# A decoder layer on eight cores: fourteen weight loads that wait for the load two ahead of each

## Chip, cores and metric

The kernel is one program on the 8 cores of one Trainium2 chip. Every core has its own engines (TensorE for matmuls, VectorE, ScalarE, GpSimd, SyncE for issuing transfers), its own SBUF and 16 DMA engines. The cores exchange nothing while the kernel runs. The time is in microseconds (us) on the device, from the slowest of the eight cores; the median of several runs is quoted.

## What is computed

A hybrid decoder layer in float32: 256 tokens, model width 2048, depth 1. Cut to what matters:

```python
h = rms(x, norm_g)
proj = h @ w_in                       # queries, keys, values, gates, indexer, merge gates
q_n = rms(heads(nq)); kc, vc = compress(nkc), compress(nvc)
o_nsa = nsa_mixer(...) * silu(nz)     # compressed, selected and window branches
o_dsa = dsa_mixer(...) * silu(dz)     # indexer, top-k keys, attention
y = sigmoid(mg_nsa) * (o_nsa @ w_up_nsa) + sigmoid(mg_dsa) * (o_dsa @ w_up_dsa)
x = x + y @ w_out
x = x + (p @ w_ple_proj) * sigmoid(rms(x, ple_norm_g) @ w_ple_gate)
```

## The kernel before

Each core owns 64 of the 256 tokens and one half of the model's columns; cores 0 and 1 share the first tokens, and so on. A core therefore reads nearly all of the weights of its half: 147 MB, each byte once. All arithmetic on them is small beside that, since the stationary side of a matmul has only the 64 own tokens (two column halves side by side).

The weights come as one stream of 143 chunks of 1 MB (128 partitions by 2048 floats) into `ring`, a buffer of 14 slots (`RING`, line 73). `BLOCKS` (lines 64 to 66) gives the order: the input projections, with the key blocks and the compression among them; the merge gates mg1 to mg3 (chunks 73 to 96), beside which the attention runs; the up projections un0, ud0, un1, ud1 (97 to 112); the output projection out0, out1 (113 to 128); ple (129); and the gate in two column blocks, ga (130 to 137) and gb (138 to 142). From chunk 2 to chunk 127 the chunks come in pairs, one transfer of 2 MB for an even chunk and the one behind it (`PAIRED`, line 74): load 100 is chunks 100 and 101, load 126 is 126 and 127. Chunks 128 and 129 are single loads of 1 MB, the eight of ga have 768 KB, the first three of gb 512 KB and its last two 256 KB (`LOADS`, line 75).

All these loads are issued by SyncE (SP) in one loop (lines 293 to 299), in order. `landed[slot]` counts up by 16 when a load has fully arrived (16 engines, one each); `LANDING` (line 88) holds for every chunk the semaphore and the count that say so. `chunk_used` counts the chunks that TensorE is done with (in `own`, line 892). Before a load of n chunks from chunk c, SP waits until c + n - 14 chunks are used, which frees its slots:

```python
if c + n > RING:
    sp.wait_ge(chunk_used, c + n - RING)
```

For a pair that means that chunk c - 13 has been used. TensorE waits for each chunk in `chunk` (line 863), multiplies it in `own` (line 888 is the matmul) and goes on to the next. In the up and output projections a pair of chunks takes 16 matmul records; VectorE merges the results (line 819) and adds the residual (line 830). At the end ScalarE applies the gate's tanh (line 576), VectorE finishes g_t (lines 853 and 856), and SP and ScalarE store the core's 256 KB of output (lines 304 and 579).

Of the kernel before, what the change touches and what calls it, by code (L numbers as in the profile page):

```python
# [66 lines left out]
START, END = {}, {}  # L67
# [4 lines left out]
N_COMMON = START["out0"] - 1  # L72
RING = 14
PAIRED = range(2, N_COMMON + 16, 2)
LOADS = [(c, 2 if c in PAIRED else 1) for c in range(N_CHUNKS) if c - 1 not in PAIRED]


def _landings():

    count, of = [0] * RING, {}  # L80
    for first, n in LOADS:
        count[first % RING] += 1
        for c in range(first, first + n):
            of[c] = (first % RING, 16 * count[first % RING])
    return of


LANDING = _landings()
# [28 lines left out]
def build(nc, x_t, vec_d, p_t, w2_d, w_small, w_stream, w_gate, w_ple, out):  # L117
# [5 lines left out]
    def sem(name):  # L123
        return ctx.enter_context(nc.semaphore(name))

    with ctx:
# [120 lines left out]
        landed = [sem(f"landed{s}") for s in range(RING)]  # L247
# [41 lines left out]
        @block.sync  # L289
        def _(sp):  # L290
            for c in range(2):
                sp.dma_start(hT[:, 8 * c:8 * c + 8, :], x_t[c].rearrange("p (k t) -> p k t", t=T)).then_inc(x_in[c], 16)
            for c, n in LOADS:
                if c + n > RING:

                    sp.wait_ge(chunk_used, c + n - RING)
                src, slot = sources[c], c % RING
                dst = ring[:, slot:slot + 2, :].rearrange("p c n -> p (c n)") if n == 2 else ring[:, slot, 0:src.shape[-1]]
                sp.dma_start(dst, src).then_inc(landed[slot], 16)

            for n, name, half in ((0, "ga", 0), (0, "ga", 1), (1, "gb", 0)):
                cols = GATES[name][0]
                sp.wait_ge(out_ready, n + 1)
                sp.dma_start(out[:, half * N + cols.start:half * N + cols.stop],
                             g_t[half * OWN:(half + 1) * OWN, cols]).then_inc(stored, 16)
            sp.wait_ge(stored, 64)
# [88 lines left out]
        def _(act):  # L395
# [178 lines left out]
            for name, (cols, _) in GATES.items():  # L574
                act.wait_ge(chunk_used, END[name])
                s.activation(g_t[:, cols], acc[bank_of(name)][:, 0:cols.stop - cols.start], ACT.Tanh, scale=half_rstd[:, 0:1]).then_inc(g_tanh, 1)
# [6 lines left out]
        def _(dve):  # L583
# [267 lines left out]
            for n, (cols, _) in enumerate(GATES.values()):  # L851
                dve.wait_ge(g_tanh, n + 1)
                v.scalar_tensor_tensor(out=g_t[:, cols], in0=g_t[:, cols], scalar=1.0, in1=ple[:, cols], op0=ALU.add,
                                       op1=ALU.mult).then_inc(g_step, 1)
                dve.wait_ge(g_step, n + 1)
                v.tensor_tensor(g_t[:, cols], g_t[:, cols], x2[:, 0, cols], ALU.add).then_inc(out_ready, 1)
# [400 lines left out]
```

## Time and profile before

| | |
|---|---|
| median of 3 runs | 445.65 us (445.24 to 446.64) |
| the profiled execution | 445.37 us |
| its span on the slowest core (6) | 443.6 us |
| spans of the eight cores | 440.8 to 443.6 us |
| TensorE busy | 386.9 us (87%) |
| VectorE, ScalarE, GpSimd busy | 112.2, 87.3, 20.7 us |
| the 16 DMA engines busy with SP's queue | 97.2% of the span |
| read from memory | 146.99 MB, 332 GB/s over the span |

Busy time of TensorE is not TensorE at its peak, since matmuls are pipelined. The page cuts the span into 40 slices of 11.09 us; a digit 9 means nine tenths or more. A DMA's time to landing runs from its issue to the semaphore and so holds all that is queued ahead of it.

### The profile page before, as it was taken

The numbers are of one execution on the slowest core, as the hardware profiler recorded it, in microseconds if no ns is written. First come the engines' busy times: TensorE is split into PE (matmuls) and PEld (weight loads), VectorE is DVE, ScalarE is ACT, GpSimd is POOL, SyncE is SP. The second block draws the span as 40 slices with busy tenths as digits, with TensorE's granted clock in tenths as the row PEclk, the third lists the DMA queues.
The fourth block names the chain that finished last, engine by engine and source line by source line (L and its number), as shares of the span: only waits on it lengthen the run. The fifth ranks groups of instructions, "written<-read, shape, count | busy, mean of one in ns | idle before, by whom it ended". The sixth has DMA issues, their size and how long they took to land.

```text
span 443.6 us, 4620 instructions; the slowest of 8 cores (440.8 to 443.6 us)
## 1 busy us (share of the span) xinstructions
PE 386.9 (87%) x1965; PEld 195.8 (44%) x1965; DVE 112.2 (25%) x231; ACT 87.3 (20%) x151; POOL 20.7 (5%) x49
## 2 busy tenths in 40 slices
PE   0699999969999999999999999999985758766966
PEld 0694332228843885238735854344421213222323
DVE  3915104724204221025214411331300101010101
ACT  3704011024123112123215213321200000000000
POOL 3001001000006001001010010000000000000010
PEclk9999888877888888888999999999999999899899
DMA  8999999999999999999999999999999999999993
GB/s 247 338 332 338 340 331 344 344 350 344 340 340 337 343 337 344 346 341 344 346 334 347 337 341 340 338 343 344 338 343 344 343 350 344 340 343 334 340 324 114
DMA packets 12581, 147.55 MB, mean 333 GB/s; under 512 B 1552, under 2 KB 1936, under 8 KB 3856
## 3 DMA queue, kind: packets, MB, share of 16 engines
q1 hardware_dynamic: 12048, 146.84, 97.2%
q10 hardware_dynamic: 512, 0.42, 0.3%
q8 instruction: 15, 0.25, 0.2%
q14 instruction: 6, 0.05, 0.0%
HBM read 146.99 MB, written 0.26 MB: 332 GB/s over the span
## 4 chain that ended last, share of the span: by engine, by line
PE 54%; DMA 32%; DVE 6%; issue 4%; ACT 3%; POOL 0%; DVEq 0%; ACTq 0%
DMA ring<-in_w_stream 25%; PE acc L888 22%; PE acc L907 8%; PE acc L909 7%; PE acc L908 7%; DMA ring<-in_w_gate 5%; PE acc L943 2%; PE acc L923 2%; PE aux_s L1060 2%; DMA vec<-in_vec 2%; ACT prob L543 1%; DVE x_own L604 1%; DVE w_lo L723 1%; ACT w_hi L426 1%; PE aux_t L958 1%
## 5 line engine op out<-in xcount | busy, mean ns | idle before, releaser
L888 PE MATMUL acc<-ring,h_own 128*64 128x512 f32 x576 | 146.1, 653 | 3.2 <-DMA ring<-in_w_stream 3.2
L888 PEld LDWEIGHTS acc<-ring,h_own 128*64 128x64 f32 x576 | 40.6, 146 | 85.7 <-issue 78.2
L907 PE MATMUL acc<-w_hi,hT_hi 128*128 128x512 f32 x128 | 54.3, 424 | 2.5 <-DVE w_lo L723 2.5
L723 DVE TENSOR_TENSOR w_lo<-ring,w_hi 128x2048 fp32r<-128x2048 f32 x16 | 37.6, 2348 | 74.6 <-ACT w_hi L426 74.6
L909 PE MATMUL acc<-w_lo,hT_hi 128*128 128x512 f32 x128 | 53.7, 420 | 0.0
L908 PE MATMUL acc<-w_hi,hT_lo 128*128 128x512 f32 x128 | 53.6, 418 | 0.0
L888 PE MATMUL acc<-ring,yT 128*64 128x512 f32 x128 | 32.8, 657 | 13.1 <-DMA ring<-in_w_stream 13.1
L888 PE MATMUL acc<-ring,oT 128*64 128x512 f32 x128 | 31.0, 626 | 13.4 <-DMA ring<-in_w_stream 13.4
L426 ACT ACTIVATE w_hi<-ring 128x2048 fp32r<-128x2048 f32 x16 | 30.6, 1912 | 52.9 <-PE acc L909 33.3
L907 PEld LDWEIGHTS acc<-w_hi,hT_hi 128*128 128x128 f32 x128 | 26.6, 208 | 11.8 <-issue 6.4
L908 PEld LDWEIGHTS acc<-w_hi,hT_lo 128*128 128x128 f32 x128 | 26.7, 209 | 5.4
L909 PEld LDWEIGHTS acc<-w_lo,hT_hi 128*128 128x128 f32 x128 | 26.5, 207 | 5.6
L943 PE MATMUL acc<-ring,hT 128*128 128x64 f32 x64 | 14.2, 423 | 15.1 <-DMA ring<-in_w_small 14.5
L888 PEld LDWEIGHTS acc<-ring,yT 128*64 128x64 f32 x128 | 9.3, 148 | 33.8 <-DMA ring<-in_w_stream 17.4
L888 PEld LDWEIGHTS acc<-ring,oT 128*64 128x64 f32 x128 | 8.8, 143 | 34.7 <-DMA ring<-in_w_stream 19.6
L943 PEld LDWEIGHTS acc<-ring,hT 128*128 128x128 f32 x64 | 13.8, 332 | 15.3 <-DMA ring<-in_w_small 14.5
L888 PE MATMUL acc<-ring,x2T 128*64 128x384 f32 (+1 forms) x128 | 16.2, 387 | 4.9 <-DMA ring<-in_w_gate 4.6
L819 DVE SCALAR_TENSOR_TENSOR mg_t<-mg_t,acc 128x512 f32<-128x512 f32 x4 | 2.8, 688 | 44.4 <-PE acc L888 44.4
L888 PEld LDWEIGHTS acc<-ring,x2T 128*64 128x64 f32 x128 | 7.5, 136 | 12.9 <-DMA ring<-in_w_gate 7.1
L404 ACT ACTIVATE yT<-aux_t 128x512 f32<-128x512 f32 x2 | 1.2, 597 | 50.0 <-PE aux_t L932 50.0
L830 DVE TENSOR_SCALAR x<-acc 128x512 f32<-128x512 f32 x2 | 1.4, 692 | 37.9 <-PE acc L888 37.9
L371 POOL TENSOR_TENSOR xf<-kvT,vec 128x240 f32<-128x240 f32 x8 | 7.5, 971 | 55.5 <-ACT kvT L404 55.5
(192 smaller groups left out, 245.9 us busy)
## 6 DMA issues: line engine op xcount, KB each, us to landing
ring<-in_w_stream SPq DMA_DIRECT2D x63, 2048.0 KB, 31.3
ring<-in_w_gate SPq DMA_DIRECT2D x8, 768.0 KB, 34.6
hT<-in_x_t SPq DMA_DIRECT2D x2, 1024.0 KB, 8.3
ring<-in_w_stream SPq DMA_DIRECT2D x2, 1024.0 KB, 26.9
ring<-in_w_gate SPq DMA_DIRECT2D x3, 512.0 KB, 24.6
ring<-in_w_ple SPq DMA_DIRECT2D x1, 1024.0 KB, 38.2
ring<-in_w_small SPq DMA_DIRECT2D x1, 832.0 KB, 12.8
ring<-in_w_gate SPq DMA_DIRECT2D x2, 256.0 KB, 22.9
```

Source lines behind the costliest of these rows:

```text
L371: g.tensor_tensor(xf[:, kv, l0:l0 + CSTR, grp * NC:(grp + 1) * NC], view[:, :, half:half + NC], vec[:, at:at + CSTR].unsqueeze(2).to_broad ...
L426: s.activation(w_hi[:, i % HI, :], ring[:, c % RING, :], ACT.Copy).then_inc(w_rounded, 1)
L543: s.activation(prob[:, br, :], prob[:, br, :], ACT.Exp, bias=neg_mx[:, br:br + 1], accum_out=rowsum[:, br + 1 if br < 2 else 3:br + 2 if b ...
L604: v.scalar_tensor_tensor(out=x_own[:, kts, :], in0=src, scalar=one, in1=x_own[:, kts, :], op0=ALU.mult, op1=ALU.add).then_inc(x_picked if ...
L723: v.tensor_tensor(w_lo[slot][:, :], ring[:, slot, :], w_hi[:, i % HI, :].bitcast(F32), ALU.subtract).then_inc(w_split, 1)
L888: e = mm.matmul(o[half * OWN:(half + 1) * OWN, 0:width], src[:, kt, :], w[:, (2 * k + half) * width:(2 * k + half + 1) * width], start=(kt ...
L907: mm.matmul(o[t][:, :], high, w_hi[:, i % HI, cols], start=(kt == 0), stop=False)
L908: mm.matmul(o[t][:, :], low, w_hi[:, i % HI, cols], start=False, stop=False)
L909: e = mm.matmul(o[t][:, :], high, w_lo[slot][:, cols], start=False, stop=(kt == KD - 1))
L923: e = mm.matmul(o[tile * NBP:(tile + 1) * NBP, 0:HID], xf[:, kv, pos, :], w[:, k * HID:(k + 1) * HID], start=(pos < 4), stop=(pos >= CLEN ...
L943: mm.matmul(o[:, t * ID:(t + 1) * ID], hT[:, kt, t * P:(t + 1) * P], w[:, kt * SMALL:kt * SMALL + ID], start=(kt == 0), stop=(kt == KD - 1))
L1060: e = mm.matmul(aux[b][half * OWN:(half + 1) * OWN, out_cols], stationary[:, half * OWN:(half + 1) * OWN], moving[half], start=starts[0], ...
```

## The change

SP gets a second wait ahead of fourteen of its loads, those of 100, 102, ..., 126. Load c is issued only when load c - 4, the second one before it, has landed. The loads before 100 and from 128 on keep the one wait that they had. The other engines' programs, the buffers, the transfers and their order are the same.

```diff
+PACED = range(START["un0"] + 3, N_COMMON + 16, 2)
...
                 if c + n > RING:
                     sp.wait_ge(chunk_used, c + n - RING)
+                if c in PACED:
+                    sp.wait_ge(landed[(c - 4) % RING], LANDING[c - 4][1])
                 src, slot = sources[c], c % RING
...
                 sp.dma_start(dst, src).then_inc(landed[slot], 16)
```

`START["un0"]` is 97 and `N_COMMON` 112, so `PACED` is range(100, 128, 2).

## Rows read from the trace of the kernel before

**Rows 1.** The page's first line: the span of the slowest core and of all.

```profile
span 443.6 us, 4620 instructions; the slowest of 8 cores (440.8 to 443.6 us)
```

**Rows 2.** The page's 40 slices, and SP's queue (packets, MB, share of 16 engines).

```profile
PEclk9999888877888888888999999999999999899899
DMA  8999999999999999999999999999999999999993
GB/s 247 338 332 338 340 331 344 344 350 344 340 340 337 343 337 344 346 341 344 346 334 347 337 341 340 338 343 344 338 343 344 343 350 344 340 343 334 340 324 114
...
q1 hardware_dynamic: 12048, 146.84, 97.2%
```

**Rows 3.** The chain that ended last, its late part: start us, us, what.

```profile
328.36 37.62 DMA ring<-in_w_stream
...
369.73 39.72 DMA ring<-in_w_stream
...
438.02 1.99 PE acc L888 x32
```

**Rows 4.** The ring's waiters from 300 to 440 us; TensorE in time order.

```profile
  DMA ring<-in_w_stream: 26.5, 14
...
329.94 3.65 PE L888 MATMUL acc<-ring,oT 128*64 128x512 f32 x16 [1.61 <-DMA ring<-in_w_stream]
...
360.58 3.65 PE L888 MATMUL acc<-ring,oT 128*64 128x512 f32 x16 [2.82 <-DMA ring<-in_w_stream]
...
366.03 1.94 PE L888 MATMUL acc<-ring,oT 128*64 128x512 f32 x8 [1.80 <-DMA ring<-in_w_stream]
...
371.97 1.94 PE L888 MATMUL acc<-ring,yT 128*64 128x512 f32 x8 [1.41 <-DMA ring<-in_w_stream]
...
378.89 5.35 PE L888 MATMUL acc<-ring,yT 128*64 128x512 f32 x16 [2.53 <-DMA ring<-in_w_stream]
...
397.37 3.23 PE L888 MATMUL acc<-ring,yT 128*64 128x512 f32 x14 [1.67 <-DMA ring<-in_w_stream]
...
409.49 7.07 PE L888 MATMUL acc<-ring,yT 128*64 128x512 f32 x24 [2.59 <-DMA ring<-in_w_stream]
```

**Rows 5.** SP's issues: start us, us; then all gate loads, ns min/median/max.

```profile
298.57 0.33 SPq L299 DMA_DIRECT2D ring<-in_w_stream  x1
...
369.73 0.33 SPq L299 DMA_DIRECT2D ring<-in_w_stream  x1
...
L299 SPq DMA_DIRECT2D ring<-in_w_gate x13: 327/1657/6092, 382.3 to 416.6; - x13
```

**Rows 6.** Windows to the end: us, busy by engine, clock, DMA share, GB/s.

```profile
93.46:443.60 350.14, 311.75 (x1601) 159.45 (x1601) 73.12 (x128) 64.92 (x111) 14.35 (x23) 0.92 0.98 334
329.93:443.60 113.67, 80.22 (x418) 28.33 (x418) 10.00 (x18) 2.91 (x6) 1.15 (x4) 0.95 0.93 318
397.37:443.60 46.23, 33.47 (x202) 13.36 (x202) 4.47 (x9) 1.72 (x4) 1.15 (x4) 0.96 0.84 279
409.49:443.60 34.11, 25.58 (x166) 10.82 (x166) 3.78 (x8) 1.72 (x4) 1.15 (x4) 0.95 0.78 260
```

**Rows 7.** The same view, the last transfers by the microsecond.

```profile
433.00:434.00 1.00, 0.71 (x8) 0.05 (x2) 0.00 (x0) 0.00 (x0) 0.00 (x0) 1.00 0.72 256
434.00:435.00 1.00, 1.00 (x8) 0.44 (x8) 0.00 (x0) 0.00 (x0) 0.00 (x0) 1.00 0.56 223
435.00:436.00 1.00, 0.89 (x12) 0.45 (x10) 0.00 (x0) 0.43 (x1) 0.00 (x0) 1.00 0.39 156
436.00:437.00 1.00, 0.89 (x17) 0.65 (x14) 0.71 (x2) 0.15 (x1) 0.00 (x0) 1.00 0.23 90
437.00:438.00 1.00, 0.88 (x16) 0.63 (x12) 0.41 (x1) 0.00 (x0) 0.00 (x0) 1.00 0.16 64
```

**Rows 8.** The stores at the end: count, KB each, median us from issue to landing.

```profile
out_cols<-g_t SPq DMA_DIRECT2D x2, 96.0 KB, 2.2
out_cols<-g_t SPq DMA_DIRECT2D x1, 32.0 KB, 1.8
```

## The prediction, made before the changed kernel was run

> **What bounds the kernel now.** I read four views in this order. First the spans of the cores: all eight lie within 440.8 to 443.6 us, so no core and no die is a case of its own [rows 1]. Then the slices of the page: the 16 DMA engines are busy in nine tenths of every slice but the first and the last, at 330 to 350 GB/s, and one queue, SP's, carries 146.84 of 147.55 MB [rows 2]. Third, the chain that ended last: from 328 us on it is made of ring transfers with short matmuls between [rows 3]. So the stream of weights sets the end, and every byte moved later, or every DMA engine left idle, counts. Fourth, TensorE in the stretch that the change touches: it stops fourteen times for a 2 MB load between 322 and 410 us, 26.5 us in all, and gets one each 6.12 us ((409.49 - 329.94) / 13, or 343 GB/s); it needs 3.65 us for most of them and 5.35 us for the slowest shown, at 378.89, in the slice from 377 to 388 us whose mean grant is 0.8. Both are below 6.12, so TensorE follows the transfers [rows 2, 4].
>
> **How deep SP's queue is now.** SP issues load c when chunk c - 13 has been used. Load 100 is issued at 298.57 us and is used at 329.94; load 126 is issued at 369.73, just after TensorE's work on the pair 112, and used at 409.49 [rows 3, 4, 5]. So at the issue of 126 the loads 114 to 124 are still on their way: six, with 126 seven.
>
> **How far the engines lie apart.** A load has landed when the slowest of its 16 engines is done, so bytes moved beyond the landed loads measure the mean lead over the slowest. I compare what is still to be moved by the list of loads with what the windows up to the end still move. After load 100: 13 x 2.097 MB, plus 10.49 MB from 128 on (2 x 1.049, 8 x 0.786, 3 x 0.524, 2 x 0.262), plus 0.26 MB of output, is 38.01 MB; moved after 329.93 us are 318 GB/s x 113.67 us = 36.15 MB. The difference, 1.86 MB, is 5.4 us at 343 GB/s. In the same way it is 6.0 us at 397.37 (load 122) and 5.5 at 409.49 (126), but only about 2.2 us (plus or minus 0.5) at 93.46 (load 24) [rows 6]. I take 5.5 us. It holds the time from last byte to waiting engine, which the tail shows to be small: bytes fall away from 433 us on in steps (256, 223, 156, 90, 64 GB/s), and some still move in the last us before the last load is seen at 438.02 [rows 7]. So about 1 us of the 5.5 is signal and 4.5 are real lead. The same rows show that slow engines speed up when others stop: 343 GB/s on 16 engines is 21.4 each, 223 / (0.56 x 16) is 24.9, 156 / (0.39 x 16) is 25.0. Their limit is what they share. Here the Trainium skill agrees (HBM Reference, Specifications): a core streaming alone gets well above its share of the pair's memory.
>
> **The change, part by part.**
> 1. *Fourteen waits added on SP, loads 100 to 126.* Each holds c until c - 4 has landed. Load 98 has no recorded wait; counting 6.12 back from 100 gives 323.8, and 317.7 for 96. Load 100 is thus issued at 317.7 instead of 298.57, 102 at 323.8, 104 at 329.94, and so on to 126 at 397.37 instead of 369.73 [rows 4, 5]. The landing is later than the use of chunk c - 13 every time (by 19 to 28 us), so the new wait always decides; the instructions themselves cost SP nothing that anyone waits for. TensorE, ScalarE and VectorE get no new wait.
> 2. *Cover of each wait.* When c is issued, c - 2 is on its way: 6.12 us of work for the slowest engine, and nothing behind it. The slowest engine goes on without a gap if new data start within 6.12 us. Nearest rows for the restart: an issue takes 0.33 us on SP, and a whole small store, issue to landing, 1.8 us (32 KB) to 2.2 us (96 KB) [rows 5, 8]. So the restart lies between 0.33 and 1.8 us; I take 1.2, nearer to the whole store, as the load's first reads have that path. The slowest engine is covered at any of these. A mean engine, 5.5 us ahead at the signal, has 0.6 us of load c - 2 left: it stands idle for 0.6 us (0 to 1.2 by the two ends). If leads spread evenly from 1 to 10 us, the part above 6.1 - 1.2 = 4.9 is cut, a mean of (10 - 4.9)^2 / (2 x 9) = 1.4 us, once; from then on nobody is further ahead than 4.9 us, and little is left to cut.
> 3. *What the idle engines cost.* Nothing, as far as the others take up their share, which the tail showed up to 25.0 / 21.4 = 1.17 times: one engine in seven may stand still. If nobody took it up, 1.4 us of transfer would be lost, but that need not delay the slowest engine either, as its queue is never empty. I take 0 (bounds 0 and 1.4).
> 4. *What is queued behind on SP.* The load 128, ple and the thirteen gate loads now come after 126's wait. Before, they went out one by one up to 416.6, the gate loads with issues of 0.33 us to 6.1 us, in the median 1.66 [rows 5]; now 128, ple and 130 to about 135 go at about 398 in one go, the rest as before. In front of them lie 124 and 126, 12 us. Eight issues at 0.33 us are 2.6 us, at the median of 1.66 some 13 us, yet the first of them, 128, needs only its own. I take 0; a gap there would show as a hole near 409.
> 5. *The end.* Against 343 GB/s, the five stretches from 433 to 438 us lack 87 + 120 + 187 + 253 + 279 = 926 KB, 2.7 us of transfer; 1 us of it is signal, 1.7 us is lead [rows 7]. That is all that an even finish could win. A lead cut from 4.5 to about 3.1 at 409 us (4.5 - 1.4) grows again over the last 29 us, where nothing is paced: from load 24 to load 100 it grew 3.2 us in 236 us, so by 0.4. The tail's 1.7 us shrink in proportion to 3.5 / 4.5, by 0.4 us; I take 0.5. After 438.02 nothing changes: 5.6 us of matmuls, gate and store [rows 3, 8].
>
> Sum: 445.37 us of the profiled execution (span 443.6 and 1.8 around it), 0 for 1 to 4, -0.5 for 5: 444.9. The median of the runs is 445.65, 0.3 above, so 445.1.
>
> A rule that speaks against the change: the Trainium skill (DMA: Bandwidth & Descriptors, Rules for kernel authors) says to issue early and wait late, so that the fixed cost of a DMA is hidden. As a mechanism here: each of the 14 loads would show a whole small transfer, 1.8 to 2.2 us [rows 8], 25 to 31 us in all, 471 to 476 us. It would need a queue that is empty at every issue, but 6.12 us of load c - 2 lie in it. I give it 1 in 100.
>
> **The rivals.**
> - *Even engines* (faster): if a few slow engines hold each landing back and the rest all sit far ahead, the waits hold the many, and the few get their share. The even taper over 4 us speaks for less; the growth of the lead from 2.2 to 5.5 us, which looks like engines that are always slower, speaks for it. With the lead down to one us, 1.5 of the 1.7 us go: 444.1.
> - *Starved queue* (slower): the lead is no fixed ranking but changes hands from load to load, and the deep queue averages it out. Landings do scatter: 5.45 us (360.58 to 366.03) to 6.92 us (371.97 to 378.89) [rows 4]. Place: SP line 299, each time that the signal of c - 4 finds engines with less than the restart time left of c - 2. It decides as soon as the mean lead stays above 4.9 us in the paced stretch and the freed share isn't taken up. Price: 1.4 us at the first waits and some 0.1 us of scatter in each of 14 loads, 2.8 us, less the 0.5 of part 5: 447.9. The far end, 0.6 us unrecovered at each wait (8 us, 453), would need 5.5 us of pure signal time, against which the bytes moved up to 438 speak.
> - *A hole behind 126*: part 4 fails, the late issues of the gate loads leave the engines empty for a us or two near 409: about 447.
> - *That the waits never bind* is excluded by part 1: the landings are 19 to 28 us later than the issues now.
>
> **How the numbers follow.** Forecast (waits bind, transfers stay saturated, lead cut a little) 0.52 at 445.1, own range 444.2 to 446.2; even engines 0.25 at 444.1; starved queue 0.20 at 447.9; hole 0.02; the rule 0.01. The range runs from 443.6 (even engines with the whole 1.7 us and the scatter of the runs, 0.4) to 447.9, where it takes in about half of the starved case: 8 in 10 and a little more. A measurement here can tell about 0.3%, 1.3 us: 444.3 to 447.0 is the same. Faster: 0.25 and 0.03 of the forecast, 0.28. Slower: 0.20 + 0.02 + 0.01 = 0.23. Same: 0.49.
>
> **What would show it.** The issues of 100 to 126 come 6.1 us apart, each at a landing, and issue to landing falls from 39 to about 12 us. The DMA share from 320 to 410 us stays at 0.97 or more; at 0.95 or below with landings more than 6.2 us apart the queue is starved. The lead, worked out as above, is 4 to 4.5 us at load 126 instead of 5.5 (with the signal's one); at 3 or less the even engines have it. The lack from 433 us on is 2.2 instead of 2.7 us. Load 126 is used at 409 plus or minus 1 us, and no hole follows. Wrong I am if landings in the paced stretch shift against 6.12 by more than 0.1 us, either way: fourteen of them are 1.4 us.

## The result, and the profile after

The changed kernel takes 446.92 us in the median (446.19 to 448.52) where the kernel before takes 445.63 us: ratio 1.0029, interval 1.0020 to 1.0039. It is slower by 1.3 us. The forecast was 445.1 us, slightly faster. Repeated on another chip (e9 below) the ratio is 1.0018 (1.0005 to 1.0031), so the size is 0.2 to 0.3%.

The first lines of the page of the changed kernel, to be read against [rows 1, 2]:

```profile
span 445.9 us, 4634 instructions; the slowest of 8 cores (440.5 to 445.9 us)
...
PEclk9999899889898997999999999999999889889999
DMA  7999999999999999999999999999899999999994
GB/s 217 332 338 337 338 334 342 340 335 341 335 340 344 345 344 344 342 342 346 335 347 350 338 344 342 345 344 345 294 332 335 345 338 337 346 341 344 328 332 138
...
q1 hardware_dynamic: 12048, 146.84, 96.9%
```

The slice from 312 to 323 us has fallen to 294 GB/s; it is the one in which the first paced load is issued. The cores have come apart too: 440.5 to 445.9 us instead of 440.8 to 443.6 (over many executions, below, the distance is 3.9 us instead of 2.9). The last slice but one and the last move more than before, since the stream ends later and more steeply.

SP's issues (start us, us), against [rows 5]:

```profile
318.28 0.34 SPq L304 DMA_DIRECT2D ring<-in_w_stream  x1
323.50 0.33 SPq L304 DMA_DIRECT2D ring<-in_w_stream  x1
328.38 0.33 SPq L304 DMA_DIRECT2D ring<-in_w_stream  x1
...
391.06 0.33 SPq L304 DMA_DIRECT2D ring<-in_w_stream  x1
397.94 0.80 SPq L304 DMA_DIRECT2D ring<-in_w_stream  x2
398.80 0.58 SPq L304 DMA_DIRECT2D ring<-in_w_ple  x1
```

Load 100 goes out at 318.28 us (before: 298.57), 126 at 397.94 (before: 369.73), each at a landing; 128, ple and the gate loads follow within a few us. So every wait decides. The chain that ended last (start us, us, what) now steps from landing to issue to landing, against [rows 3]:

```profile
335.35 12.35 DMA ring<-in_w_stream
...
397.94 11.11 DMA ring<-in_w_stream
...
409.10 4.97 PE acc L893 x23
414.06 26.22 DMA ring<-in_w_gate
...
440.33 1.99 PE acc L893 x32
```

From issue to landing a load takes 11 to 13 us instead of 38 to 40. Load 126 is used at 409.10, where it was used at 409.49; no hole opens behind it. The last load is seen at 440.33 us instead of 438.02.

The windows (us, busy by engine, clock, DMA share, GB/s) show the hole by the microsecond:

```profile
316.00:317.00 1.00, 1.00 (x6) 0.29 (x4) 0.00 (x0) 0.00 (x0) 0.00 (x0) 1.00 0.90 295
317.00:318.00 1.00, 1.00 (x14) 0.60 (x12) 0.00 (x0) 0.00 (x0) 0.00 (x0) 1.00 0.70 295
318.00:319.00 1.00, 1.00 (x22) 0.83 (x18) 0.00 (x0) 0.00 (x0) 0.00 (x0) 1.00 0.41 164
319.00:320.00 1.00, 1.00 (x10) 0.49 (x10) 0.51 (x2) 0.00 (x0) 0.00 (x0) 1.00 1.07 229
320.00:321.00 1.00, 1.00 (x6) 0.14 (x2) 0.93 (x4) 0.00 (x0) 0.00 (x0) 1.00 0.68 180
321.00:322.00 1.00, 1.00 (x6) 0.40 (x6) 0.07 (x1) 0.34 (x2) 0.00 (x0) 1.00 0.65 262
```

Against 343 GB/s these six lack 48 + 48 + 179 + 114 + 163 + 81 = 633 KB, 1.85 us of transfer on core 6. Engines stand idle before the issue at 318.28, and the rate is still low in the third us behind it. The same view of the tail, against [rows 7]:

```profile
437.00:438.00 1.00, 0.11 (x4) 0.12 (x4) 0.18 (x1) 0.58 (x1) 0.00 (x0) 1.00 0.87 342
438.00:439.00 1.00, 1.00 (x16) 0.76 (x16) 0.93 (x2) 0.00 (x0) 0.00 (x0) 1.00 0.38 150
439.00:440.00 1.00, 0.92 (x17) 0.85 (x16) 0.00 (x0) 0.00 (x0) 0.00 (x0) 1.00 0.16 61
440.00:440.33 0.33, 0.18 (x5) 0.00 (x1) 0.00 (x0) 0.00 (x0) 0.00 (x0) 1.00 0.42 109
```

The transfers run at the full rate to 438 us and end within two us: they lack 193 + 282 + 77 = 552 KB, 1.6 us, against 2.7 before. The tail is 1.1 us shorter, more than the 0.5 forecast.

**Where the time went, over all cores.** One core's trace holds accidents (core 6 had already moved 0.5 MB less by 100 us, 324 against 329 GB/s, before any paced load). So I took the mean rate of all eight cores in three stretches, kernel before against kernel after: 314 to 324 us, 341.6 against 321.8 GB/s; 324 to 340 us, 342.6 against 323.4; 340 to 400 us, 344.0 against 339.6. In transfer time at 343 GB/s that is 0.6, 0.9 and 0.8 us lost, 2.3 us together. Only in the first stretch is the mean DMA share down (0.92 instead of 1.00); in the other two it is 0.99 and 1.00, so 1.7 of the 2.3 us are a lower rate of engines that are recorded as busy. The tail gave back 1.1 us: in the 7 us up to the last landing the cores lack 1.5 us of transfer in the mean instead of 2.6. The mean span rose by 1.6 us (442.2 to 443.8). The lead of the engines, worked out as in the forecast but as a mean over all cores and the loads 100 to 126, fell from 3.9 us to 2.4 us (good to about 0.2 us). The stretch from 340 to 400 us on core 5, before and after:

```profile
340.00:400.00 60.00, 42.81 (x200) 14.13 (x198) 5.24 (x9) 1.20 (x2) 0.00 (x0) 0.91 1.00 343
340.00:400.00 60.00, 43.10 (x204) 14.39 (x203) 5.07 (x9) 1.19 (x2) 0.00 (x0) 0.94 1.00 339
```

Each of these figures is from one execution. Over the 14 executions of the changed kernel the mean core takes 443.5 us, the slowest 445.3 and the distance between the first and the last core is 3.9 us; over 21 of the kernel before on a chip of about the same speed (e1 to e4) it is 442.8, 444.2 and 2.9 us. So only 0.7 us of the loss is in the mean core, and some 0.4 us is cores that come apart.

The cores of a pair lose unequally. The window from 314 to 324 us of core 4, before and after, and then of its neighbour, core 5:

```profile
314.00:324.00 10.00, 10.00 (x68) 4.18 (x66) 1.51 (x5) 1.13 (x3) 0.00 (x0) 1.00 1.00 346
314.00:324.00 10.00, 10.00 (x70) 4.11 (x68) 1.51 (x5) 1.16 (x4) 0.00 (x0) 1.00 0.79 267
```

```profile
314.00:324.00 10.00, 10.00 (x68) 4.16 (x66) 1.51 (x5) 1.14 (x3) 0.00 (x0) 1.00 0.99 346
314.00:324.00 10.00, 10.00 (x68) 4.14 (x66) 1.51 (x5) 1.13 (x3) 0.00 (x0) 1.00 1.00 364
```

Core 4 has its hole here and falls by 79 GB/s; core 5 rises by 18. So the neighbour takes up less than a quarter of what core 4 leaves, and the pair together moves 631 GB/s instead of 692. In no pair does the neighbour make the loss good: cores 0 and 1 move 653 instead of 671 GB/s, 2 and 3 665 instead of 683, 6 and 7 625 instead of 687.

### The profile page after: what moved, and what is told of

Same layout as the page of the kernel before. It is cut to its first block, busy times and chain, and to the rows that moved or that the text cites. A ratio compares the mean times of both kernels' runs of the same rounds, so it can differ in the third digit from the quotient of the medians.

```text
span 445.9 us, 4634 instructions; the slowest of 8 cores (440.5 to 445.9 us)
## 1 busy us (share of the span) xinstructions
PE 373.9 (84%) x1965; PEld 187.7 (42%) x1965; DVE 111.8 (25%) x231; ACT 87.4 (20%) x151; POOL 20.8 (5%) x49
## 4 chain that ended last, share of the span: by engine, by line
PE 44%; DMA 42%; DVE 6%; issue 4%; ACT 3%; POOL 0%; DVEq 0%; SPq 0%; ACTq 0%
DMA ring<-in_w_stream 35%; PE acc L893 18%; PE acc L912 6%; PE acc L914 6%; PE acc L913 6%; DMA ring<-in_w_gate 6%; PE acc L948 2%; DMA vec<-in_vec 2%; PE aux_s L1065 2%; ACT prob L548 1%; DVE x_own L609 1%; DVE w_lo L728 1%; ACT w_hi L431 1%; DVE sq_sum L618 1%; PE acc L955 1%
## 5 line engine op out<-in xcount | busy, mean ns | idle before, releaser
L893 PE MATMUL acc<-ring,h_own 128*64 128x512 f32 x576 | 138.9, 624 | 14.7 <-DMA ring<-in_w_stream 14.7
L893 PEld LDWEIGHTS acc<-ring,h_own 128*64 128x64 f32 x576 | 39.0, 141 | 92.1 <-issue 70.2
L912 PE MATMUL acc<-w_hi,hT_hi 128*128 128x512 f32 x128 | 51.2, 400 | 3.4 <-DVE w_lo L728 3.3
L914 PE MATMUL acc<-w_lo,hT_hi 128*128 128x512 f32 x128 | 50.9, 398 | 0.0
L913 PE MATMUL acc<-w_hi,hT_lo 128*128 128x512 f32 x128 | 50.8, 397 | 0.0
L893 PE MATMUL acc<-ring,oT 128*64 128x512 f32 x128 | 32.7, 660 | 11.5 <-DMA ring<-in_w_stream 11.5
L912 PEld LDWEIGHTS acc<-w_hi,hT_hi 128*128 128x128 f32 x128 | 24.6, 192 | 13.2 <-issue 7.4
L914 PEld LDWEIGHTS acc<-w_lo,hT_hi 128*128 128x128 f32 x128 | 24.5, 192 | 5.3
L913 PEld LDWEIGHTS acc<-w_hi,hT_lo 128*128 128x128 f32 x128 | 24.6, 192 | 5.1
L928 PE MATMUL acc<-ring,xf 128*32 128x256 f32 x128 | 8.5, 425 | 1.7 <-DMA ring<-in_w_stream 1.7
```

The source lines that it names most:

```text
L893: e = mm.matmul(o[half * OWN:(half + 1) * OWN, 0:width], src[:, kt, :], w[:, (2 * k + half) * width:(2 * k + half + 1) * width], start=(kt ...
L912: mm.matmul(o[t][:, :], high, w_hi[:, i % HI, cols], start=(kt == 0), stop=False)
L913: mm.matmul(o[t][:, :], low, w_hi[:, i % HI, cols], start=False, stop=False)
L914: e = mm.matmul(o[t][:, :], high, w_lo[slot][:, cols], start=False, stop=(kt == KD - 1))
L928: e = mm.matmul(o[tile * NBP:(tile + 1) * NBP, 0:HID], xf[:, kv, pos, :], w[:, k * HID:(k + 1) * HID], start=(pos < 4), stop=(pos >= CLEN ...
```

## Experiments

Theory A: the one emptying of the queues at load 100 costs, and then nothing. Theory B: the thin queue (one load of cover behind the wait) costs at every paced load. Theory C, formed after the first group: engines that are held close together move the same bytes more slowly. The runs e5 to e8 and e13 to e15 fell on chips where the kernel before takes 453.6 us, the others on chips where it takes 444.6 to 445.9; every ratio is to the kernel before on the same chip.

### e1: only load 100 waits

```diff
-PACED = range(START["un0"] + 3, N_COMMON + 16, 2)
+PACED = range(START["un0"] + 3, START["un0"] + 4)
```

> Only load 100 waits for the landing of 96; loads 102 to 126 go as before. Theory A (entry): the 1.3 us of the whole change are the one emptying of the queues at load 100, where 1.9 us of transfer are missing on core 6 from 316 to 322 us; this kernel then has the same hole and, as the lead grows again unpaced to some 3.5 us by the end, less of the shorter tail: 446.6 to 447.2. Theory B (thin queue): the paced stretch runs some 1% below the unpaced rate all along (about 339 against 344 GB/s from 340 to 400 us), and the entry is small beside it: 445.6 to 446.2. The lead right after load 100 should be about 2.5 us by both.

446.55 us against 445.88, ratio 1.0010 (0.9996 to 1.0025). The lead is 2.9 us at load 100 and still 3.2 at 124: once cut, it hardly grows again in 80 us. The mean rate from 340 to 400 us is 342.8 GB/s, against 339.6 with all fourteen waits. By the medians the entry is the smaller part of the loss (0.1 of 0.3%); the two intervals just overlap, the rates are further apart. Theory A alone does not carry it.

### e2: three loads ahead

```diff
-sp.wait_ge(landed[(c - 4) % RING], LANDING[c - 4][1])
+sp.wait_ge(landed[(c - 6) % RING], LANDING[c - 6][1])
```

> The same fourteen loads wait for the landing of c - 6, three loads ahead. Cover behind each wait is two loads, 12.2 us, above the mean lead of 5.5 us. Theory A: no hole at 318 us and no shorter tail, 445.4 to 445.9, lead at load 126 5 us or more. Theory B: what costs is the number of bytes outstanding, so about half of the loss stays: 446.1 to 446.4.

445.57 us, ratio 0.9995 (0.9985 to 1.0005); lead 3.6 us. All fourteen waits still decide when SP issues. With two loads of cover, 12.2 us, they cost nothing and win nothing.

### e3: every load from 16 on is paced

```diff
-PACED = range(START["un0"] + 3, N_COMMON + 16, 2)
+PACED = range(16, N_COMMON + 16, 2)
```

> All 2 MB loads from 16 to 126 wait for c - 4. Theory A: the wait starts when the engines are still close together (lead about 1 us), so no hole of more than 0.5 us opens anywhere, the lead stays at about 2 us to the end and the tail is shorter by 1 us: 444.4 to 445.2. Theory B: 1% of some 340 paced us is lost, 448 to 450, with 339 GB/s instead of 343 between 100 and 300 us.

450.76 us, ratio 1.0101 (1.0087 to 1.0114): 4.9 us for 56 paced loads. Two windows of its slowest core and the line of SP's queue; the kernel before has 342 and 341 GB/s in these windows on its core 6, and 97.2% of 443.6 us [rows 2].

```profile
100.00:200.00 100.00, 99.52 (x477) 59.13 (x476) 22.72 (x16) 24.22 (x27) 9.39 (x12) 0.81 1.00 335
200.00:300.00 100.00, 99.59 (x494) 59.06 (x494) 30.10 (x55) 27.73 (x49) 3.80 (x7) 0.94 1.00 340
...
q1 hardware_dynamic: 12048, 146.84, 97.4%
```

The rate is down and the DMA share is still 1.00. In the mean of the cores it is 337.5 and 339.2 GB/s, against 342.4 and 342.9 in the kernel before. The share of SP's queue times the span, meaned over the eight cores, is the time in which packets were under way: 430.1 us in the kernel before, 431.9 in the changed one, 435.9 here. The whole loss, and a bit more, is in packets that took longer; idle engines would have left this sum as it was. The step from 430.1 to 431.9 us alone would say little: the one profiled execution of e1 has 431.8 us, the repeated changed kernel (e9) 430.8. The rise to 435.9 us is beyond that scatter. It is against a queue that runs dry, and it made theory C. Half of the 16 KB packets from 100 to 300 us are as quick as before (0.63 us); the slowest twentieth takes 1.26 us or more instead of 1.22.

### e4: one load ahead

```diff
-sp.wait_ge(landed[(c - 4) % RING], LANDING[c - 4][1])
+sp.wait_ge(landed[(c - 2) % RING], LANDING[c - 2][1])
```

> The same fourteen loads wait for the landing of c - 2, the load just ahead, so each queue is empty at each issue. It measures the restart: landings come 2 MB at the full rate (6.1 us, or less, since the engines run together and then empty) plus signal and restart apart. Predicted restart 1.2 us and signal 1 us: spacing 8.3 us, 14 x 2.2 = 31 us more, 476. If restart and signal together are 3 to 4 us, which would explain why the two-ahead wait brought the lead down to 2 us, spacing is 9 to 10 us and the time 485 to 500.

481.90 us, ratio 1.0804, between the two figures of the expectation. It measures the restart. SP's issue on the slowest core, core 2, and its windows around it:

```profile
332.19 0.33 SPq L304 DMA_DIRECT2D ring<-in_w_stream  x1
```

```profile
330.00:331.00 1.00, 0.00 (x0) 0.00 (x0) 0.00 (x0) 0.00 (x0) 0.00 (x0) 1.00 0.81 328
331.00:332.00 1.00, 0.00 (x0) 0.00 (x0) 0.00 (x0) 0.00 (x0) 0.00 (x0) 1.00 0.12 49
332.00:333.00 1.00, 0.83 (x2) 0.24 (x4) 0.00 (x0) 0.00 (x0) 0.00 (x0) 0.64 0.00 0
333.00:334.00 1.00, 1.00 (x6) 0.37 (x4) 0.00 (x0) 0.00 (x0) 0.00 (x0) 0.50 0.00 0
334.00:335.00 1.00, 1.00 (x6) 0.35 (x4) 0.00 (x0) 0.00 (x0) 0.00 (x0) 0.50 0.86 246
```

The same on core 0:

```profile
329.15 0.33 SPq L304 DMA_DIRECT2D ring<-in_w_stream  x1
```

```profile
328.00:329.00 1.00, 0.00 (x0) 0.00 (x0) 0.00 (x0) 0.00 (x0) 0.00 (x0) 1.00 0.12 49
329.00:330.00 1.00, 0.87 (x4) 0.34 (x6) 0.00 (x0) 0.00 (x0) 0.00 (x0) 1.00 0.00 0
330.00:331.00 1.00, 1.00 (x8) 0.39 (x6) 0.00 (x0) 0.00 (x0) 0.00 (x0) 1.00 1.33 262
```

On core 2 the issue is at 332.19 and the engines begin beyond 334, on core 0 it is at 329.15 and they begin at about 330. The restart scatters: over the issues of 102 to 126 on all cores the first packet of the load starts 0.6 to 2.3 us behind the issue, in the mean 1.15, and the mean engine starts at 1.8 us. The last packet ends 0.35 us ahead of the landing. The spacing of the landings is 8.65 us on core 2 (8.4 in the mean of the cores), 2.5 us above 6.12; 14 times that are 35 us, the 36 measured. The Trainium skill (DMA: Bandwidth & Descriptors, Anatomy of one DMA) gives about 2 us of fixed cost to a DMA issued from GpSimd, most of it behind the last byte. Here, on SP's queue, the larger share lies ahead of the first.

### e5: only the last three loads

```diff
-PACED = range(START["un0"] + 3, N_COMMON + 16, 2)
+PACED = range(N_COMMON + 10, N_COMMON + 16, 2)
```

> Only the last three 2 MB loads, 122, 124 and 126, wait for c - 4; the entry falls at about 378 us. Theory A (emptying once is what costs): the full hole of the changed kernel, 0.5 us or more, and the short tail kept, since only 30 us are left to drift apart: 445.4 to 446.2. Theory C (engines that run close together move the same bytes more slowly, in the whole time in which they are close): the entry plus 60 us at 1 to 5% less bandwidth, 0.6 to 3 us, less 1 us of tail: 446.2 to 447.5. The 16 us after the hole should show 325 to 333 GB/s by theory C, at a DMA share of 0.99 or more, and 343 by theory A.

Ratio 1.0024 (1.0008 to 1.0039), 1.1 us more. The lead falls from 4.2 us at load 118 to 2.4 at 126. From 400 to 410 us the cores move 307.5 GB/s in the mean at a DMA share of 0.99, against 336.9 in e6, which has no paced load. Three waits cost nearly as much as fourteen; that the last thirty us are too short to spread the engines again would fit, and is not shown. By the last part of the expectation that speaks for C, though a part of this dip only follows the surge with which the engines restart: in e10 below the cores move 292 GB/s in the mean in the three us behind the issue, 364 in the next six, and 326 in the eight behind those.

### e6 and e7: rows without padding

```diff
-PITCH = 2 * CHUNK + 384
+PITCH = 2 * CHUNK
```

> No paced load; the only change to the kernel before is that the rows of a pair lie 16,384 bytes apart in memory, not 17,920 (the 384 padding floats behind each row are gone). It is the control for the next run. If the pitch matters even while the engines are 5.5 us apart, the time rises by more than 2 us; if it matters only when they run together, it stays within 1 us of 445.9.

> Loads 16 to 126 wait for c - 4 as in e3, with rows 16,384 bytes apart. Theory C in the form that engines close together collide at addresses of the same phase: the pitch without padding makes it worse, and the distance to e6 is well above the 4.9 us that pacing cost in e3 (8 us or more). Thin-queue theory B (less is outstanding, the addresses don't matter): the distance to e6 is the same 4.9 us, 4 to 6.

Without pacing (e6) the ratio is 1.0005 (0.9983 to 1.0028), with loads 16 to 126 paced (e7) 1.0139 (1.0099 to 1.0179). The distance, 1.3%, is not told apart from e3's 1.0% and e13's 1.4%. Where the rows lie in memory makes no difference that these runs can see, close together or not; the form of theory C that blames addresses colliding through this pitch found no support; other ways in which addresses could meet were not tried. Time with packets under way again holds the loss: 437.7 us in e6, 444.7 in e7.

### e8: three loads ahead from 16 on

```diff
+PACED = range(16, N_COMMON + 16, 2)
...
+sp.wait_ge(landed[(c - 6) % RING], LANDING[c - 6][1])
```

> Loads 16 to 126 wait for c - 6, three loads ahead. Control for the 56 added waits themselves: each decides when SP issues, as in e3, but the cover is 12.2 us and the engines may lie up to some 10 us apart. If a wait as such costs 0.09 us (4.9 / 56), 450.8; if the loss comes from the engines being held close or starved, 445.4 to 446.2, with 342 to 343 GB/s from 100 to 300 us.

Ratio 1.0016 (0.9997 to 1.0036), lead 4.1 us, packets under way for 437.7 us, as in e6. Nearly every one of the waits decides here too (446 of 448 over the cores). So 56 added waits as such cost at most a few tenths of a per cent; the loss of e3 needs the short cover.

### e9 to e12: the change again, one wait, a shift, an earlier wait

e9 is the changed kernel again. e10 is e1 again. In e11 two small transfers go ahead of load 100:

```diff
+if c == PACED[0]:
+    for t in (x2T, x2):
+        sp.dma_start(t[0:8, :, :].rearrange("p a b -> p (a b)"), w_stream[0, 0:8, 0:COLS]).then_inc(spare_in, 16)
...
+            dve.wait_ge(spare_in, 32)
```

The last line is a wait of VectorE ahead of its work on the up projections, so that the two buffers are free again by then. e12 has `PACED = range(60, 61)`.

> The changed kernel once more, as the reference for the runs of this group on the same chip. Ratio to the kernel before 1.002 to 1.004; in the trace a hole at the first paced load, 315 to 325 GB/s in the ten us behind it, then about 1% under the unpaced rate.

> Only load 100 waits for 96, repeated beside e9, e11 and e12. Theory C (engines close together move bytes more slowly): again 1.0005 to 1.0025 and less than e9 by about 0.002; the hole, then about 320 GB/s for eight us at a DMA share of 0.99 although six loads are queued, then 342.

> As e10, but ahead of load 100 SP issues two small transfers of 8 partitions by 4 KB into a buffer that is free there, so that those DMA engines which carry them start load 100 some 8 KB later, half of one of their 16 KB packets. If the slow stretch behind the hole comes from packets that begin and end in step on all engines, it goes: 335 GB/s or more between 324 and 332 us and a time 0.5 us under e10. If it comes from the engines reading the same part of the load within a few us of each other, a shift of 0.4 us changes nothing: the stretch stays at 315 to 328 and the time within 0.3 us of e10.

> Only load 60 waits, for 56, some 120 us earlier, in the part where TensorE does not wait for every load. The lead there is between the 2.2 us at load 24 and the 5.4 us at load 100, and 230 us remain to grow it again. The transfers run at full share there too, so what is not moved is missing at the end: a smaller hole (0.5 to 1 us of transfer) and a slow stretch behind it, no shorter tail: 0.3 to 1.3 us over the kernel before. If slack of TensorE covered it, 0.

| | ratio | interval | lead, us | GB/s, 340 to 400 us |
|---|---|---|---|---|
| e9, all fourteen | 1.0018 | 1.0005 to 1.0031 | 2.4 | 339.1 |
| e10, load 100 | 1.0007 | 0.9995 to 1.0019 | 3.0 | 344.0 |
| e11, load 100, shifted | 1.0010 | 1.0000 to 1.0021 | 2.9 | 345.0 |
| e12, load 60 | 1.0006 | 0.9994 to 1.0018 | 3.3 | 343.0 |

On one chip, the fourteen waits lower the rate from 340 to 400 us by 1.4% against one wait at load 100, and by 1.1% against one at load 60. This repeats the first trace of the changed kernel: 0.9 us lost from 340 to 400 us, where it was 0.8. The entry repeats less well: from 314 to 340 us the changed kernel had lost 1.5 us against the trace of the kernel before, e9 lost 0.4 against the same trace. One wait is not told apart from none, wherever it stands; e10 lies 0.0011 below e9, where 0.002 was expected. Over all executions the mean core takes 0.7 us longer in e9 than in the kernel before, and the slowest 1.0. The shift did nothing: from 324 to 332 us e11 moves 297 to 330 GB/s, e10 305 to 336. Packets that begin in step are thus not the cause, or half a packet on some of the engines does not break the step; the shift itself is by the expectation's account of the two transfers, and no view shows it engine by engine.

### e13 to e15: as close, with fewer waits

```diff
-PACED = range(16, N_COMMON + 16, 2)
+PACED = range(16, N_COMMON + 16, 4)    # e14; e15: step 8
```

> All 2 MB loads from 16 to 126 wait for c - 4 once more, as the reference for e14 and e15 on the same chip: ratio 1.008 to 1.012, mean lead over all cores 2.4 us, mean rate from 100 to 300 us 338 to 339 GB/s.

> Only every second load (16, 20, ..., 124) waits for c - 4; the one between goes out right behind it. Every wait finds the same 6.1 us of cover, but there are 28 of them, not 56. If each wait that leaves the queues thin costs its own share (theory B), half of e13's loss: 1.004 to 1.006 and 340 to 341 GB/s. If the loss comes from the engines lying close together (theory C), and the lead stays at 2.4 to 2.8 us, nearly all of it stays: 1.008 or more.

> Every fourth load (16, 24, ..., 120) waits for c - 4, 14 waits. A single wait left the lead at 3.0 us for 80 us in e1 and e10, so here it should stay at 2.5 to 3 us throughout. Theory B: a quarter of e13's loss, 1.002 to 1.003, 342 GB/s. Theory C: 1.007 or more.

| | waits | ratio | interval | lead, us | packets under way, us |
|---|---|---|---|---|---|
| e13 | 56 | 1.0139 | 1.0088 to 1.0190 | 2.1 | 442.1 |
| e14 | 28 | 1.0110 | 1.0069 to 1.0150 | 2.6 | 443.3 |
| e15 | 14 | 1.0109 | 1.0078 to 1.0139 | 2.9 | 440.9 |

e13 lies above its expectation, with 331.2 and 334.2 GB/s from 100 to 200 and 200 to 300 us in the mean of the cores; this chip is a slower one than e3's. A quarter of the waits brings about four fifths of the loss, and by the intervals perhaps all of it. Theory B, a cost for each wait, falls: it wanted 1.002 to 1.003 for e15. In e15 four loads go out together, so five are on their way behind an issue and one at the next wait; and yet its slowest core runs at a full DMA share and a low rate throughout:

```profile
100.00:200.00 100.00, 88.38 (x476) 52.39 (x478) 20.02 (x16) 23.52 (x27) 7.35 (x12) 0.95 1.00 329
200.00:300.00 100.00, 95.91 (x491) 55.86 (x489) 32.48 (x56) 28.51 (x50) 3.80 (x7) 1.00 1.00 332
```

I laid its trace over itself at 87 of its paced issues on all cores. The mean rate is 338 GB/s just ahead of the issue, 323 to 331 in the second and third us behind it, 348 to 352 in the two after those, which makes up for it, and 331 to 337 for the rest of the 25 us to the next one. So there is no hole at the wait that would hold the loss: the slow us and the fast ones behind the issue about cancel, and the rest of the interval is low at a share of 0.99 to 1.00. From 100 to 200 us the mean over the cores is 333.6 GB/s, against 335.8 in e6; from 200 to 300 us 334.6 against 338.5. (e6 is level with the kernel before and ran on another chip, on which the kernel before takes the same time.)

The slowest core loses more than the mean one in all of these. Over all executions the mean core takes 4.1, 3.7 and 3.4 us longer than in the kernel before, the slowest 5.6, 5.0 and 4.9 us, and the distance between the first and the last core is 6.2 to 6.4 us instead of 3.5. In e3 it is 2.9 us for the mean core, 4.5 for the slowest, and 5.7 us of distance instead of 2.9.

## Why the prediction was wrong

- *What bounds the kernel*: right. In the profiled executions 2.3 us of transfer are lost from 314 to 400 us and 1.1 us come back in the tail, and the mean span is 1.6 us longer.
- *The lead, 5.5 us*: right for core 6 only, which was the slowest. Over all cores it is 3.9 us. A mean over cores was to be had and was not taken.
- *Part 1, every wait decides, from 317.7 to 397.37 us*: right; 318.28 and 397.94.
- *Part 2, the restart, 1.2 us*: right for the first packet (1.15 us in the mean of e4), low for the mean engine (1.8 us, the upper bound) and for the slowest starts (2.3 us). The lead can then be no more than 6.1 - 1.8 = 4.3 us at a signal in the mean, not 4.9; it fell to 2.4, not to 4. Why it fell so far stays open.
- *Part 3, idle engines cost nothing*: this is the step that failed. The term was put at 0, with the reason that the others take up the share, as they do in the tail; and the forecast took the rate to stay the same wherever the engines are busy ("transfers stay saturated"). The runs show neither. Core 4 lost 79 GB/s and its neighbour gained 18, every pair moved less, and over all cores the entry moved 321.8 instead of 341.6 GB/s, 0.6 us. By the Trainium skill (HBM Reference, Specifications) the two cores of a domain share its bandwidth. The 18 GB/s fit that, but core 5 gives back far less than core 4 leaves. And behind the hole came what I had not counted at all: 1.7 us in the first trace at a DMA share of 0.99 to 1.00 and a lower rate. The part of it that comes back in e9 is the paced stretch from 340 to 400 us, at a rate 1.3% lower (0.8 us, 0.9 in e9).
- *Part 4, no hole behind 126*: right, 409.10 us.
- *Part 5, tail 0.5 us shorter*: right in sign; 1.1 us on core 6 and in the mean, as the lead fell further.
- *What would show it*: the DMA share stayed above 0.97, as the forecast wanted, and yet the landings of 100 to 126 came 6.24 us apart in the mean of the cores instead of 6.11. That is 0.13 us, beyond the 0.1 that the prediction had named as its sign of being wrong; core 6 alone, with its issues 6.13 us apart, hid it.
- *The rivals*: the starved queue named the right sign and place, with 447.9 us somewhat too high. Of its reason one part is borne out, that holding the engines together takes away what the deep queue gave; but it wanted the engines to stand without work, and outside the entry they don't. The even engines got their lead (below 3 us) and a shorter tail, but not the time: the rate took more than the tail gave. The case that had 1 in 100, a queue that is empty at each issue, did not come about here; e4 makes it, and it costs 36 us instead of 25 to 31.

The windows show the hole and the low rate directly, and the runs show that the loss needs the short cover (e2, e8), grows with the paced stretch (e3), and does not go by the number of waits (e14, e15), by the row pitch (e6, e7) or, as far as e11 can tell, by a shift of half a packet. Why packets then take longer stays open, and so does why the cores come apart. Closeness as a mean lead is not the whole of it: e10 has a lead of 3.0 us and moves 344 GB/s from 340 to 400 us, as the kernel before does in its trace; e15 has 2.9 us and lies 0.7 to 1.2% under e6. The difference is that in e10 the lead is left alone after one cut and in e15 it is cut every 25 us. The two ran on different chips. A run that keeps the engines close with no wait at all was not tried. None of the versions beats the kernel before; e2 is level with it.

## What to carry to other kernels

In a stream that saturates memory on every core, a wait can cost although the slowest DMA engine never runs dry. Here most of the cost came at a full DMA share, so a share of 1.00 does not show that the rate is whole: compare the GB/s too. Give a paced queue at least two transfers of cover behind the wait (here 12 us), or leave it deep; with one transfer (6 us) every version with many waits lost. Read leads and rates as means over all cores, since the slowest core's trace holds its accidents, and spans over many executions, since one trace is one draw.

## What the hardware showed that was not expected

- With an empty queue 0.6 to 2.3 us pass from SP's issue to the first packet of a 2 MB load, 1.15 in the mean, and 1.8 us until the mean engine starts; from the end of the last packet to the landing it is 0.35 us (e4).
- The lead of the engines hardly grows after one cut: 2.9 us at load 100 and 3.2 at 124 in e1.
- Held close again and again, the engines stay recorded as busy and move about 1% less (1.3% in the changed kernel, 1.4 and 1.1% in e3); the sum of the packets' time rises by 5.8 us for 4.9 us of loss (e3).
- The cores come apart when the stream is paced: 5.7 us between the first and the last instead of 2.9 (e3), 6.2 to 6.4 instead of 3.5 (e13 to e15).
- A row pitch of 16,384 bytes is as fast as 17,920 here (e6, 1.0005).
